# A decoder layer with 32 experts: another queue order, a tenth expert buffer, and the router by token tiles

**Trace summary.** One profiled execution on the slowest core, in us unless ns is written; L12 is line 12 of the kernel. 1 busy time (PEld: TensorE's weight loads), 2 busy tenths in 40 slices (PEclk: granted clock), 3 DMA queues, 4 the chain that ended last, 5 costly groups with the idle time before them and its releaser, 6 DMA issues.

```text
span 543.0 us, 6894 instructions
## 1 busy us (share of the span) xinstructions
PE 439.4 (81%) x2797; PEld 310.6 (57%) x2797; DVE 223.2 (41%) x343; ACT 170.6 (31%) x254; POOL 17.5 (3%) x46
## 2 busy tenths in 40 slices
PE   1899896999999999999795899929577593939395
PEld 0689895999787787887675555414124150414142
DVE  2655995365799774846534602100101020101003
ACT  3539535853654363434223012200102020201100
POOL 8300000000000000000000000000000000000000
PEclk9899997989999999999996589978979696979889
DMA  8947764044441364994839107999999999999962
GB/s 305 318 142 250 252 215 154 1 156 156 154 156 22 134 231 157 409 386 172 310 154 390 75 1 264 423 423 422 421 421 421 422 422 421 422 423 420 423 278 77
DMA packets 35269, 146.70 MB, mean 270 GB/s; under 512 B 2515, under 2 KB 3648, under 8 KB 22960
## 3 DMA queue, kind: packets, MB, share of 16 engines
q1 hardware_dynamic: 33968, 143.76, 68.1%
q10 hardware_dynamic: 560, 2.10, 1.0%
q0 software_dynamic: 720, 0.55, 0.4%
HBM read 145.35 MB, written 1.05 MB: 270 GB/s over the span
## 4 chain that ended last, share of the span: by engine, by line
PE 57%; DMA 24%; DVE 12%; ACT 3%; issue 3%; SPq 1%; DVEq 0%; ACTq 0%
DMA ring<-in_exp_w_up 23%; PE psum L1299 19%; PE psum L1574 13%; PE psum L1295 7%; PE psum L1487 6%; DVE wl L792 3%; PE psum L1553 2%; PE psum L1459 2%; PE psum L1599 1%; PE psum L1607 1%; PE psum L1521 1%; DMA tok<-in_x 1%; PE psum L1318 1%; DVE a_rnn L898 1%; PE psum L1388 1%
## 5 line engine op out<-in xcount | busy, mean ns | idle before, releaser
L792 DVE TENSOR_TENSOR wl<-ring,wh 128x2048 fp32r<-128x2048 f32 (+1 forms) x38 | 84.7, 2237 | 52.8 <-ACT wh L538 50.1
L538 ACT CAST wh<-ring 128x2048 fp32r<-128x2048 f32 (+1 forms) x38 | 70.9, 1868 | 70.4 <-PE psum L1299 27.3
L1299 PE MATMUL psum<-wh,xh 128*128 128x512 f32 (+1 forms) x176 | 68.0, 389 | 4.2 <-ACT wh L538 2.7
L1574 PE MATMUL psum<-ring,yT 128*32 128x512 f32 x128 | 67.6, 689 | 0.0
L1299 PE MATMUL psum<-wh,xl 128*128 128x512 f32 (+1 forms) x176 | 67.5, 386 | 0.0
L1233 DVE COPY a_moe<-psum 128x256 f32<-128x256 f32 x8 | 3.4, 424 | 144.3 <-PE psum L1580 144.3
L1574 PE MATMUL psum<-odd,yT 128*32 128x512 f32 x192 | 34.5, 701 | 27.6 <-DMA ring<-in_exp_w_up 27.6
L1574 PE MATMUL psum<-a_att,yT 128*32 128x512 f32 x128 | 33.2, 678 | 28.6 <-DMA ring<-in_exp_w_up 28.5
L748 ACT ACTIVATE a_moe<-psum 128x256 f32<-128x256 f32 x8 | 3.1, 383 | 149.1 <-PE psum L1574 149.1
L1295 PE MATMUL psum<-xh,wh 128*128 128x256 f32 x160 | 42.6, 302 | 2.2 <-ACT a_rnn L608 2.2
L1299 PE MATMUL psum<-wl,xh 128*128 128x512 f32 (+1 forms) x176 | 41.9, 380 | 0.0
(11 more groups left out here) (280 smaller groups left out, 621.5 us busy)
## 6 DMA issues: line engine op xcount, KB each, us to landing
ring<-in_exp_w_down SPq DMA_DIRECT2D x32, 1024.0 KB, 17.2
ring<-in_w_in SPq DMA_DIRECT2D x13, 2048.0 KB, 7.7
odd<-in_exp_w_gate SPq DMA_DIRECT2D x12, 1024.0 KB, 25.5
odd<-in_exp_w_up SPq DMA_DIRECT2D x12, 1024.0 KB, 27.0
a_att<-in_exp_w_gate SPq DMA_DIRECT2D x8, 1024.0 KB, 19.9
a_att<-in_exp_w_up SPq DMA_DIRECT2D x8, 1024.0 KB, 22.0
ring<-in_exp_w_gate SPq DMA_DIRECT2D x8, 1024.0 KB, 18.0
ring<-in_exp_w_up SPq DMA_DIRECT2D x8, 1024.0 KB, 20.1
```

Of the source, the lines that this page charges most:

```text
L538: a.copy(high, src).then_inc(hi_ready, 1)
L792: signal(v.tensor_tensor(low, src, halves(m, wh)[1].bitcast(fp32), ALU.subtract), lo_ready, m + 1)
L1299: ins = t_.matmul(bank(name)[:, 0:n], xp[:, kk, i * P:(i + 1) * P], wv[:, k, :], start=start, stop=stop)
L1574: ins = t_.matmul(h_ps[e * SLOTS:(e + 1) * SLOTS, :].rearrange("p (m f) -> p m f", m=2), xg[:, k, e * SLOTS:(e + 1) * SLOTS], ws[e][:, k], ...
```

**Old kernel.**

| | us |
|---|---|
| median of 3 runs | 547.43 (546.75 to 547.55) |
| the profiled execution | 545.1 |
| its span, first to last instruction | 543.0 |

**Computes.**

```python
xn = RMSNorm(x)
rnn_x, rnn_y, q, k*, v*, gates, sc_B, sc_C, sc_h, merge_gates = xn @ W_in      # W_in: 1024 x 6936
y_rnn = gelu(rnn_y) * RG_LRU(conv4(rnn_x))
y_nsa = g_cmp*Att_cmp + g_sel*Att_sel + g_win*Att_win                          # 8 heads, 2 kv heads
y_sc  = sc_B * conv3(sc_C * sc_h)
x = x + W_o( sum_b sigmoid(merge_gate_b) * (y_b @ P_b) )
x2 = RMSNorm(x)
grp = argmax(x2 @ wg + bg)                      # one of 4 groups of 8 experts
e1, e2 = top2(softmax((x2 @ we + be)[grp]))     # two experts of it
x = x + sum_{e1,e2} weight_e * (silu(x2 @ w_gate[e]) * (x2 @ w_up[e])) @ w_down[e]
```

**Modification.** The arithmetic is the same but for the order of sums and where the second norm is applied. Its parts:

- **Ten buffers.** `odd` gets a fourth buffer, half of which lies on `gate`; the descriptor area of dynamic transfers shrinks to 8192. `a_sc` becomes part of `a_rnn`, and x2T moves to yT.
- **Group 0 by channel pairs.** Its four gate/up buffers hold two channel blocks of all four experts each; the products of each pair raise `kpair_done` by one. The queue order is rewritten: gate/up of group g+1 (in the order 3, 0, 1, 2) before down of group g, the last group's down by rows. Parts of the first loads come earlier (before sc and gb1) or as halves during the output product.
- **Start.** x tile by tile (norm, transposes, xh), q loaded in two halves.
- **Mixer.** The vector parameters are turned right after q; the lambda chain moves up; GpSimd does half the convolution; the compressed values' bias comes before two splits, the tanh before the compressed keys' root; compressed scores are one bank, eight products; the next unit's scores stand between turning and weighting.
- **Output product.** Its first channel half starts when half the merges are done, and its second goes token tile by token tile. x1 is turned without the norm; the gain lies in the router weights, and the norm's factor is multiplied on the logits. GpSimd and ScalarE make the normed tokens for the gather.
- **Router by token tiles,** with `max` (eight largest) in place of compare and reduce.
- **Residual.** x1 is added into the PSUM sums by four products with the identity (`sums_begin`). The final copies go to VectorE and ScalarE, which issues two of the stores.
- **Loop.** The first and the last expert group are written out; the last has no gather, and its down products start with row half 0.

```diff
-NDOUBLE = 3
+NDOUBLE = 4
...
+        odd.append(sb("odd3", [P, SLOT]))
+        gate = odd[3][:, SLOT // 2:].rearrange("p (a n) -> p a n", a=4)
...
+        FIRST = (3, 0, 1, 2)
...
+            def first_group(j):
+                dst = even[j].rearrange("p (m e n) -> p m e n", m=2, e=EG)
+                for m, w in enumerate((wg_v, wu_v)):
+                    sp.dma_start(dst[:, m], w[0][:, :, j * 2 * F:(j + 1) * 2 * F]).then_inc(even_full[j], 16)
...
+                if name == "sc":
+                    odd_half(3, 0)
+                if name == "gb1":
+                    sp.wait_ge(y_sc_ready, 1)
+                    first_group(2)
                 if name == "w1":
                     full(sp, "o3")
-                    experts(0, 0)
-                    experts(0, 1)
+                    first_group(0)
+                    first_group(1)
...
             used(sp, "w1")
-            experts(0, 3)
-            full(sp, "p1_3")
-            experts(0, 2)
-            for j, name in ((4, "wo0"), (5, "wo1")):
-                used(sp, name)
-                experts(0, j)
+            first_group(3)
+            sp.wait_ge(lo_ready, PI["wo0", 0] + 1)
+            down_half(0, 0)
+            sp.wait_ge(merged_ready, 4)
+            odd_half(3, 1)
+            sp.wait_ge(lo_ready, PI["wo1", 0] + 1)
+            down_half(0, 2)
+            sp.wait_ge(lo_used, ENDED.count(None))
+            odd_half(0, 0)
...
             full(sp, "wo3")
-            for j in range(NDOUBLE):
+            odd_half(0, 1)
+            for j in (1, 2):
                 experts(1, j, True)
...
+            def gate_up_next(g, js):
+                for j in js:
+                    if g == 1:
+                        sp.wait_ge(kpair_done, FIRST.index(j) + 1)
                     else:
-                        sp.wait_ge(down_done, it * 2 + (j - 5))
-                    experts(g, j, odd_group)
...
+                        sp.wait_ge(kpair_done, g * 4)
+                    experts(g + 1, j, g % 2 == 0)
+            for g in range(1, NG - 2):
+                gate_up_next(g, FIRST)
+                sp.wait_ge(down_done, g * 2)
+                experts(g, 4)
+                experts(g, 5)
+            gate_up_next(NG - 2, FIRST[:2])
+            sp.wait_ge(down_done, (NG - 2) * 2)
+            experts(NG - 2, 4)
+            experts(NG - 2, 5)
+            gate_up_next(NG - 2, FIRST[2:])
+            sp.wait_ge(down_done, (NG - 1) * 2)
+            down_by_row(NG - 1)
...
+            for k in range(RNN_TAPS):
+                for ct in range(2):
...
+                        step(g.tensor_scalar(rr[:, ct, :], src, wk, None, ALU.mult))
+                settle()
+                for ct in range(2 if k else 0):
+                    ins = g.tensor_tensor(u[:, ct, :], u[:, ct, :], rr[:, ct, :], ALU.add)
...
+            pool.wait_ge(x_again, 32)
+            for i in range(4):
...
+                g.tensor_tensor(tok[:, t, :].rearrange("p (k q) -> p q k", k=KD)[:, q],
...
+            x_high(0)
+            splits(1)
+            x_high(1)
+            x_high(2)
+            x_high(3)
             splits(3)
...
+            groups(0)
+            picks(0)
+            rstd2(1)
+            groups(1)
+            first_hot(0, hot_t0, 1)
+            picks(1)
+            first_hot(1, hot_ready, 1)
...
+            def attend(n):
+                turn_probs(n)
+                if n + 1 < len(UNITS):
+                    scores(n + 1)
+                weighted(n)
...
+            pe.wait_ge(mT_low, 2)
+            for load in ("wo0", "wo1"):
+                for low in range(2):
+                    for t in range(TT):
+                        ins = out_pass(load, 0, t, low)
+                    ins.then_inc((hi_used, lo_used)[low], 1)
+                if load == "wo0":
+                    turn_merged(2)
+                    turn_merged(3)
+            pe.wait_ge(mT_low, 4)
+            for load in ("wo0", "wo1"):
+                for low in range(2):
+                    out_pass(load, 1, 0, low)
+            for low in range(2):
+                out_pass("wo0", 1, 1, low)
+            turn_x1(0)
+            turn_x1(1)
+            out_pass("wo1", 1, 1, 0)
+            pe.wait_ge(rw_ready, 1)
+            logits(0, 0)
+            out_pass("wo1", 1, 1, 1)
+            turn_x1(2)
+            logits(0, 1)
+            turn_x1(3)
+            logits(1, 0)
+            logits(1, 1)
...
+            def sums_begin():
+                pe.wait_ge(counts_read, 1)
+                for b in range(4):
+                    t_.matmul(y_ps[:, b, :], ident[:, :], x1[:, b // 2, b % 2 * CB:(b % 2 + 1) * CB], start=True, stop=True)
...
+            expert_group(0, False, 0, first=True)
+            pe.wait_ge(rounds_ready, 1)
+            nx = pe.value_load(nextra[0:1, 0:1], min_val=0, max_val=MAXR - 1)
+            with pe.Fori(0, nx * (NG // 2) + (NG // 2 - 1)) as i:
+                expert_group(i * 2 + 1, True, i)
+                expert_group(i * 2 + 2, False, i + 1)
+            expert_group(nx * NG + (NG - 1), True, nx * (NG // 2) + (NG // 2 - 1), final=True)
...
-    nc = bacc.Bacc("TRN2", target_bir_lowering=False, num_devices=1)
+    nc = bacc.Bacc("TRN2", target_bir_lowering=False, num_devices=1, dynamic_dma_scratch_size=8192)
```

More of the change, by code:

```diff
@@ L234, in trunk @@
         t_ps = psum[:, 7, :]
+        rl_ps = [bank(f"wo{t}")[:, 0:KR] for t in range(TT)]
+        pos_ps = [bank(f"wo{2 + t}")[:, 0:E] for t in range(TT)]
+        count_ps = t_ps[:, 0:E]
         slot_full = [sem(f"slot_full{i}") for i in range(RING)]
@@ L754, in _ @@
                 a.copy(o_sb[:, 0:CB], xo[:, 0, :]).then_inc(o_act, 1)
+            with act.Fori(0, nx * NG + (NG - 1)) as it:
+                expert_group(it, False)
+            expert_group(nx * NG + (NG - 1), True)
+            for hf in range(2):
+                act.wait_ge(scatter_done, nx * (2 * NG) + (2 * NG - 1 + hf))
+                c = slice(hf * CB, (hf + 1) * CB)
+                a.copy(x1[:, 1, c], y_ps[:, 2 + hf, :]).then_inc(y_act, 1)
+                act.wait_ge(y_act, hf + 1)
+                act.dma_start(out[0, P:2 * P, c], x1[:, 1, c]).then_inc(stored, 16)
         @block.vector
@@ L891, in _ @@
             for k in range(RNN_TAPS):
-                for ct in range(CT):
+                for ct in range(2, CT):
                     src = rxp[:, ct, k:k + S]
@@ L972, in _ @@
                    kc_mean, 1)
+            splits(12)
             maxima(0)
@@ L1134, in _ @@
-            for t in range(TT):
-                name = f"x2T{2 * t + 1}"
-                full(dve, name)
-                free(v.tensor_copy(x2T[:, 4:8, t * P:(t + 1) * P], bank3(name, 4, P)), name)
-            for t in range(TT):
-                full(dve, f"rl{t}")
-                free(v.tensor_tensor(lg[:, t, :], bank(f"rl{t}")[:, 0:KR], rb[:], ALU.add), f"rl{t}")
-            settle()
-            def rtv(i, m=E):
-                return rt[:, i, :, 0:m]
-            def wide(ap, m):
-                return bc(ap.unsqueeze(2), [P, TT, m])
@@ L1286, in split_block @@
                                 open_(name)
+                            if turned and not low:
+                                wait_freed(f"{turned}{2 * i + hf}")
                             for c in range(2 if channels else 1):
@@ L1466, in _ @@
             attend(0)
-            scores(1)
             def gates(b, half):
@@ L1499, in _ @@
             attend(2)
-            scores(3)
             gates(2, 0)
@@ L1540, in _, with out_pass @@
-            t_.matmul(bank("pos")[:, E:2 * E], tri[:, :], A[:, 1, :], start=True, stop=False)
-            t_.matmul(bank("pos")[:, E:2 * E], ones[:, :], A[:, 0, :], start=False, stop=True)
-            t_.matmul(bank("pos")[:, 2 * E:3 * E], ones[:, :], A[:, 0, :], start=True, stop=False)
-            close(t_.matmul(bank("pos")[:, 2 * E:3 * E], ones[:, :], A[:, 1, :], start=False, stop=True), "pos")
+            def out_pass(load, hf, t, low):
+                m = PI[load, hf]
+                name = f"wo{2 * t + int(load[2])}"
+                pe.wait_ge((hi_ready, lo_ready)[low], m + 1)
+                wv = halves(m, (wh, wl)[low])[1]
+                if hf == 0 and not low:
+                    open_(name)
+                for k in range(KH):
+                    kk = hf * KH + k
+                    for xp in ((xh,) if low else (xh, xl)):
+                        ins = t_.matmul(bank(name), xp[hf][:, k, t * P:(t + 1) * P], wv[:, k, :],
+                                        start=kk == 0 and xp is xh and not low, stop=kk == KD - 1 and low == 1)
+                if hf == 1 and low:
+                    close(ins, name)
+                return ins
```

733 lines of the change are left out of this document (431 added, 302 removed).

**Estimate beforehand.** Engines bound mixer and router, the weight stream the experts: first expert product 284.0 + 183.2 to the last gate/up landing + 21.6 tail = 488.8 us span, plus 4.4 outside it: 493 us, range 484 to 508.

**Outcome.** Faster: a run takes 11.2% less time than it did.

| | us |
|---|---|
| before, median of 4 runs | 547.09 (545.73 to 547.55) |
| after, median of 4 runs | 485.90 (485.28 to 486.57) |
| ratio | 0.8885, 95% interval 0.8865 to 0.8906 |
| after, span of the profiled execution | 483.5 |

A forecast was written before the change was run, and what follows sets the result against it.

The forecast's parts named there:

- G0: The first gate/up product of the experts, forecast to start at 284.0 us instead of 318.7.
- The stream: Expert weight loads from first expert product to last gate/up landing: 183.2 us instead of 198.2, -15.0 us.
- The tail: Work after the last gate/up weight lands: 21.6 us instead of 26.05, -4.4 us.
- The router: From 283.8 us to the first expert product: a reordered router, -20.0 us.
- The front: Start of the kernel: first weight product at 13.0 us instead of 18.55, -5.5 us.
- The stretch bound by VectorE: Mixer from 48.5 to 89 us: next block starts at 84.0 instead of 89.15, -5.4 us with 0.3 from the first.
- the term for these waits and for the compressed scores: Mixer: TensorE's idle of 2.59 and 2.16 us on bias and tanh; compressed scores 16 instructions, not 32, -1.6 us.
- (c): Rival, better than thought: clock stays up through start and router, 2.1 and 2 us fall away: 487 us; chance 0.10.
- (a): Rival: engines' gains half lost as GpSimd and VectorE hinder each other, timetable slips, TensorE's clock drops: 504 us; chance 0.22.
- (b): Rival: the expert queue still runs dry, 2 to 3 us in each of five groups: 506 us; chance 0.10.
- (d): Rival: slower than before, as waiting gate/up reloads hold up down weights, from 7.7 us in each of seven groups; chance 0.02.
- (e): Rival: the preloads don't land before the first expert product, so 5 us of the tenth buffer are lost: 498 us; chance 0.06.

The follow-up runs named there:

- a_nine: The changed kernel with its fourth odd buffer (the tenth buffer) not filled in advance but loaded first when the stream starts: 489.56 us, ratio 0.8975.
- a_reload_late: The changed kernel with the first four expert reloads waiting for all four channel pairs of group 0, not one each: 491.28 us, ratio 0.8979.
- b_order_alone: The kernel before with only the reordering: tanh ahead of the compressed keys' root, compressed values' bias ahead of two splits: 538.72 us, ratio 0.9868.
- a_order_back: The changed kernel with the root again ahead of the tanh and two splits ahead of the compressed values' bias: 491.50 us, ratio 0.9002.
- b_filled: The kernel before with TensorE's two stalls filled by computing the products of i0 and i1 three times each: 546.16 us, ratio 0.9998.
- a_down_expert: The changed kernel with the last group's down weights loaded by experts and used when all have landed, not by row halves: 486.35 us, ratio 0.8893.
- a_router_copy: The changed kernel with VectorE's copy of the gathered tokens moved ahead of the two wide position and weight tables: 486.14 us, ratio 0.8883.
- a_router_busy: The changed kernel with VectorE's copy of the gathered tokens moved ahead and 21 idle transposes in TensorE's router waits: 483.89 us, ratio 0.8854.
- b_scores_bank: The kernel before with only the compressed scores changed to one bank, eight products of 128 rows by 32 columns: 543.05 us, ratio 0.9946.

**Why the prediction was right, and by how much it missed.**

**What bounds** was right: G0, the way to the last gate/up landing, and the tail add up, a_nine and a_reload_late show that the stream bounds, and b_order_alone that a microsecond ahead of it is one at the end.

**The stream**: 184.7 us after G0 instead of 183.2. Group 0's down product was done 18.9 us after G0, as worked out (19.0), with 3 us of cover left; nowhere did the queue run dry. The rate was 420 in the long row, not 422, which is 0.8 of the 1.5 us.

**The tail**: 20.9 instead of 21.6 us, but its last wait is on the last down weights (0.25 us), which I had landing before TensorE needs them. They land 11.5 us behind the last gate/up weights and not 9.9.

**The router**: 14.7 forecast, 14.7 measured. What I said of its clock (0.7 to 1.4 us for a quarter of the gather, hidden under VectorE) was only half right: the gather ended 0.13 us behind VectorE's chain (277.08 and 276.95). No run took parts of the router's change, its largest term, out again; where the 20 us came from is read from the traces alone. From the output product's end to the last logits' end it was 17.6 us (283.8 to 301.4) and is 3.5 (263.2 to 266.7); from there to the start of the gather (now of its last 24 instructions), VectorE's small instructions in the main, it was 10.3 and is 5.3; from there to the first expert product it was 7.0 and is 5.9.

**The front**: first product at 13.03 (forecast 13.0).

**The stretch bound by VectorE**: -5.9 instead of -5.4, but the reasons given were partly wrong. The order of the waits alone brings the next block to 84.20 in the kernel before (forecast 84.0 for all parts together). GpSimd's half of the convolution was credited with part of it and brings nothing; it takes 1.1 us an instruction on average, not 0.6. The 0.5 us beyond the forecast is at the start: the first 24 products took 7.1 us in the kernel before (18.55 to 25.68), whose clock was 0.94 from 18.5 to 48.5 us, and take 6.6 now (13.03 to 19.58) at 1.00. The Trainium skill (SBUF — State Buffer, Who interferes with whom) has a VectorE instruction with two SBUF inputs and a GpSimd instruction that reads SBUF exclude each other. This agrees with VectorE's 0.64 us instead of 0.42 beside GpSimd; that it is the port and not something else, no run here shows.

**The step that failed** is the term for these waits and for the compressed scores: each was sized by its idle time or its instructions alone (4.75 and 1.6 us). Measured alone they are worth 7.2 and 3.0 us, because the granted clock falls behind them. That is 3.9 us of the 6.1 by which the first expert product came earlier than forecast (277.9, not 284.0). I had read the clock only as a row's mean over 40 us (0.98 in the earlier trace rows, a row that ends where the first dip begins) and in slices of 13.6 us. The rows around it in the same table stood below 1 and I passed them over:

```profile
18.50:48.50 30.00, 29.95 (x147) 25.76 (x148) 14.67 (x10) 14.23 (x19) 0.46 (x1) 0.94 0.72 214
...
89.00:135.00 46.00, 44.98 (x357) 44.30 (x357) 22.82 (x33) 27.38 (x47) 0.00 (x0) 0.91 0.32 113
```

The rest is 0.5 in the stretch itself, 1.2 behind the first output product, and 0.5 that stays open (0.2 if the clock's loss is taken from its rows, 4.2 us, and not from the runs). Where the changed kernel's clock falls behind its one long wait, the first expert product would come some 1.5 us later than in the profile shown; its other three executions have spans of 484.1 to 484.8 us and a mean clock of 0.946 to 0.947 instead of 0.951.

**The time outside the span** was taken as 4.4 us, the median of before less the span of one execution; after, it is 2.4 (485.9 less 483.5). The profiled execution of before was itself 2.3 us faster than its median. That made 2.0 of the 7.1 us; 6.1 came from G0, -1.5 from the stream, 0.7 from the tail, less 0.2 by rounding.

**The rivals**: (c), better than thought, came nearest by its number, 487 at a chance of 0.10, but not by its way: the router's clock stayed at 0.77, and the 2.1 us and the wait ahead of the first reload (1.97 us, 2.2 forecast) did not fall away. I had put the clock's fall down as a risk and not seen that the kernel before was paying it already, in the mixer. Of (a) the hindrance on VectorE came true, without a cost; (b) did not happen. (d) had its condition unmet: no down load went out late. (e) did not happen either, but it was near: the preloads still move at 459 GB/s from 276 to 277 us and end less than a microsecond ahead of the first expert product. That product, at 277.9, also lies ahead of the 281 to 288 that were to show the forecast.

**What to carry to other kernels.**

In a kernel with one saturated stream at its end, count bytes left, start, and tail; the engines' work ahead counts one to one, and the number of buffers filled in advance counts bytes over rate. Price a stall of TensorE by its idle time and by the granted clock of the products behind it, in more than one execution, read stretch by stretch and not as a mean over 40 us. Before work is moved to a slower engine, look whether the relieved engine then waits: here an order of waits did what half a convolution did not.

**What the runs showed of the hardware.**

- Two waits of TensorE, 2.2 to 2.6 us and 2.2 us with 1.1 us of products between them, were followed by 5 us at a granted clock of 0.50 in the kernel before and in a_order_back. Without the waits (b_order_alone, the changed kernel), or with most of them filled by repeated products (b_filled), these 5 us stood at 1.00.
- A single wait of 2.14 us was followed by a clock of 0.73 over 5 us in three traces (a_down_expert, a_reload_late, a_router_copy) and of 1.00 in the changed kernel's and a_router_busy's, with the same program up to there.
- A busy TensorE can lose clock too: behind 32 instructions of the compressed scores with 64 rows and 15 columns the clock stood at 0.72 for 6 us without an idle moment; with 16 of 128 rows and 32 columns it stood at 1.00 (b_scores_bank).
- 21 useless transposes in the router's waits raised its clock from 0.77 to 1.00 and shortened the stretch by 2.2 to 2.4 us; the whole kernel was 1.7 us faster, 1.8 either way. The same trick in the mixer kept the clock at one place and lost it at later ones, and won nothing (ratio 0.9998).
- GpSimd's instructions of 128x256 took 0.8 to 1.7 us each, by kind, beside a busy VectorE, whose instructions then took 0.64 us and not 0.42.
